# Half of the weight splits of an attention stage moved from VectorE to GpSimd, with a new order of projections and transposes

## The edit

Even units of the attention stage are subtracted by GpSimd, odd ones by VectorE (`split_odd`). On TensorE the rotary and the plain query projection become one step (`project_rope_q`) behind the first head's transposes, where only the plain one was; ahead of the first pair the rotary swap comes behind the key projections. ScalarE splits the first three units two takes ahead of the end of the mixer before, and its order within a pair changes with TensorE's; VectorE scales the previous head's gate ahead of the second mask, and multiplies it ahead of the second scaling.

```diff
--- before.py
+++ after.py
@@ -1328,13 +1328,12 @@
             in_ready = {}
             q_hi, q_lo = cqn_hi, cqn_lo
 
-            def project_rope():
+            def project_rope_q(pair):
 
                 project_split(q_hi, q_lo, 4)
-                return pn[0]
-
-            def project_q():
+                raw = pn[0]
                 project_split(q_hi, q_lo, 4)
+                return raw
 
             def swap_q(pair, raw):
                 pe.wait_ge(S("proj_taken"), raw)
@@ -1422,20 +1421,17 @@
                     ins.then_inc(S("unit_used" if end_of_unit[i] is None else "proj_done"), 1)
 
             pe.wait_ge(S("mla_lo"), DT + 2 + 4)
-            raw = project_rope()
-            project_q()
+            raw = project_rope_q(0)
+            project_k_q_k(0)
             swap_q(0, raw)
-            project_k_q_k(0)
             for pair in range(AH // 2):
                 a, b = 2 * pair, 2 * pair + 1
                 more = pair + 1 < AH // 2
                 scores(pair)
                 project_gate()
-                if more:
-                    raw = project_rope()
                 transpose_probs(a)
                 if more:
-                    project_q()
+                    raw = project_rope_q(pair + 1)
                 else:
                     project_gate()
                 values(a)
@@ -2024,6 +2020,8 @@
                 split_hi(units_ahead(int(starts[taken_n[0] + 1 + parts_done[0]])))
 
             for b, t in enumerate(OUT_ENDS + [5, 6, 7]):
+                if b == 6:
+                    split_hi(rw_end + HALVES)
                 take_and_square(mo[:, t, :], b, out_bank(t), scale=V("norm_post_2", t))
             norm_root(T2, D)
 
@@ -2037,7 +2035,6 @@
             for t in range(DT):
                 act.wait_ge(S("hg_ready"), 2 * DT + t + 1)
                 nc.scalar.activation(vg_hi[:, t, :], vg[:, t, :], ACT.Copy).then_inc(S("mla_hi"), 1)
-            split_hi(rw_end + 2)
             for b in range(2):
                 take_and_square(ckv[:, b, :], b)
 
@@ -2069,11 +2066,9 @@
                         act.wait_ge(S("cq_ready"), 2 + t + 1)
                         nc.scalar.activation(cqn_hi[:, t, :], cqn[:, t, :], ACT.Copy).then_inc(S("mla_hi"), 1)
 
-            def take_rope(pair):
+            def take_rope_q(pair):
                 split_ahead()
                 take(qr[:, pair % 2, 0, :])
-
-            def take_q():
                 split_ahead()
                 take(hin[:, 0, 0, 0:T1])
 
@@ -2118,25 +2113,22 @@
                 act.wait_ge(S("at_o_taken"), hd + 1)
                 nc.scalar.activation(om_hi[:, hd, :], om[:, hd, :], ACT.Copy).then_inc(S("mla_hi"), 1)
 
-            take_rope(0)
-            take_q()
+            take_rope_q(0)
             take_k_q_k(0)
             for pair in range(AH // 2):
                 a, b = 2 * pair, 2 * pair + 1
                 more = pair + 1 < AH // 2
                 exponential(a)
-                exponential(b)
                 if pair:
                     tanh_gate(a - 1)
+                exponential(b)
                 take_gate(a)
-                if more:
-                    take_rope(pair + 1)
+                if pair:
+                    round_out(a - 1)
                 take_pT(a)
                 tanh_gate(a)
-                if pair:
-                    round_out(a - 1)
                 if more:
-                    take_q()
+                    take_rope_q(pair + 1)
                 else:
                     take_gate(b)
                     round_out(a)
@@ -2742,13 +2734,13 @@
             n1 = p0 + len(RW_OUTS) * PAIRS
 
             n1 += 8
-            low = [rw_end]
-
-            def split_all(upto):
-
-                while low[0] < min(upto, len(unit_start)):
-                    split_lo(dve, V_, low[0], ("w_lo_even", "w_lo_odd")[low[0] % 2])
-                    low[0] += 1
+            odds = [rw_end // 2]
+
+            def split_odd(upto):
+
+                while 2 * odds[0] + 1 < min(upto, len(unit_start)):
+                    split_lo(dve, V_, 2 * odds[0] + 1, "w_lo_odd")
+                    odds[0] += 1
 
             def next_root():
 
@@ -2760,6 +2752,7 @@
                 dve.wait_ge(S("mla_hi"), n)
                 V_.tensor_tensor(lo_, full, hi.bitcast(F32), ALU.subtract).then_inc(S("mla_lo"), 1)
 
+            split_odd(rw_end + 2)
 
             next_root()
             dve.wait_ge(S("proj_taken"), n1)
@@ -2770,7 +2763,6 @@
             link(V_.scalar_tensor_tensor(out=eps_sd, in0=sd[:, :], scalar=EPS, in1=sd[:, :], op0=ALU.mult, op1=ALU.mult))
             for t in range(DT):
                 lower_rows(vg_lo[:, t, :], vg[:, t, :], vg_hi[:, t, :], t + 1)
-            split_all(rw_end + 1)
 
             sums = [4]
 
@@ -2785,29 +2777,25 @@
             mean_of(mean_v, T2, eps_sd, D)
             dve.wait_ge(S("lat_ready"), 1)
             link(V_.tensor_scalar(eps_v, mean_v, EPS, None, ALU.mult))
-            split_all(rw_end + 2)
             next_root()
             link(V_.reciprocal(rs[:, :], root_v))
-            split_all(rw_end + 3)
             mean_of(mean_k, T2, eps_v, 256)
-            split_all(rw_end + 4)
             next_root()
             link(V_.reciprocal(fac_k, root_k))
             for t in range(2):
                 V_.scalar_tensor_tensor(out=ckvn[:, t, :], in0=ckv[:, t, :], scalar=V("mla_kv_norm_2", t), in1=fac_k,
                                         op0=ALU.mult, op1=ALU.mult).then_inc(S("cq_ready"), 1)
+            split_odd(rw_end + 4)
             cosb, sinb = C("cos", T2), C("sin", T2)
             dve.wait_ge(S("swapped"), 2)
             link(V_.tensor_tensor(kr[:, 1, :], kr[:, 0, :], cosb, ALU.mult))
             link(V_.tensor_tensor(kr[:, 0, :], bank[3][:, 0:T2], sinb, ALU.mult))
             link(V_.tensor_tensor(kr[:, 1, :], kr[:, 1, :], kr[:, 0, :], ALU.add))
             V_.tensor_tensor(kr[:, 1, :], kr[:, 1, :], rs[:, :], ALU.mult).then_inc(S("kr_ready"), 1)
-            split_all(rw_end + 5)
             for t in range(2):
                 lower_rows(ckvn_lo[:, t, :], ckvn[:, t, :], ckvn_hi[:, t, :], DT + t + 1)
-            split_all(rw_end + 8)
+            split_odd(rw_end + 8)
             mean_of(mean_q[:, 0:T1], T1, eps_v[:, META:], 512)
-            split_all(rw_end + 9)
             next_root()
             link(V_.reciprocal(fac_q[:, 0:T1], root_q[:, 0:T1]))
             for t in range(4):
@@ -2815,7 +2803,7 @@
                                         op0=ALU.mult, op1=ALU.mult).then_inc(S("cq_ready"), 1)
             for t in range(4):
                 lower_rows(cqn_lo[:, t, :], cqn[:, t, :], cqn_hi[:, t, :], DT + 2 + t + 1)
-            split_all(head_unit + 2)
+            split_odd(head_unit + HALVES)
 
             def rotate_q(pair):
                 q = qr[:, pair % 2]
@@ -2878,38 +2866,35 @@
                 for half in range(2):
                     V_.tensor_scalar(h_tok[:, t, 512 * half:512 * half + 512], bank[4 + 2 * t + half][:, :], nm[:, 0, t:t + 1], None, ALU.mult)
             rotate_q(0)
-            split_all(head_unit + 4)
             for pair in range(AH // 2):
                 a, b = 2 * pair, 2 * pair + 1
                 mask(a)
                 maximum(a)
+                if pair >= 1:
+                    gate_scaled(a - 1)
                 mask(b)
                 maximum(b)
                 scaled(a)
                 if pair >= 1:
-                    gate_scaled(a - 1)
-                scaled(b)
-                if pair >= 1:
                     gated(a - 1)
                     output(a - 1)
+                scaled(b)
                 gate_scaled(a)
-                split_all(head_unit + 4 * pair + 5)
+                split_odd(head_unit + 4 * pair + 5)
                 gated(a)
                 if pair >= 1:
                     lower_out(a - 1)
-                split_all(head_unit + 4 * pair + 6)
                 output(a)
                 if pair < last:
                     rotate_q(pair + 1)
-                split_all(head_unit + 4 * pair + 7)
+                split_odd(head_unit + 4 * pair + 7)
                 lower_out(a)
-                split_all(min(head_unit + 4 * pair + 8, out_unit + HALVES))
             gate_scaled(AH - 1)
             gated(AH - 1)
             output(AH - 1)
-            split_all(out_unit + 3)
+            split_odd(out_unit + 3)
             lower_out(AH - 1)
-            split_all(out_unit + 8 + 2)
+            split_odd(out_unit + 8 + 2)
             dve.wait_ge(S("vec_loaded"), 32)
             first_out = gate_taken[AH - 1] + OUT_PARTS
             for half in range(2):
@@ -2922,7 +2907,7 @@
                 if half == 0:
                     dve.wait_ge(S("norm_sq"), SQUARES + 2)
                     V_.tensor_scalar(nm[:, 0, 2:4], nm[:, 0, 0:2], 1.0 / D, EPS, ALU.mult, ALU.add).then_inc(S("at_max"), 1)
-                    split_all(len(unit_start))
+                    split_odd(len(unit_start))
             norm_n[0] += 1
```

(9 more changed lines are left out.)

## The computation

```python
def _mla_mixer(x, pos, w_in, q_norm, w_q_up, kv_norm, w_kv_up, w_out):
    B, L, _ = x.shape
    H = MLA_HEADS                      # 16 heads, 128 + 64 (rotary), values 128
    h = x @ w_in
    c_q, c_kv, k_rope, g = jnp.split(h, [Q_LORA, Q_LORA + KV_LORA, Q_LORA + KV_LORA + QK_ROPE], axis=-1)
    q = (_rms_norm(c_q, q_norm) @ w_q_up).reshape(B, L, H, QK_NOPE + QK_ROPE)
    q_nope, q_rope = q[..., :QK_NOPE], _rope(q[..., QK_NOPE:], pos)
    kv = (_rms_norm(c_kv, kv_norm) @ w_kv_up).reshape(B, L, H, QK_NOPE + V_HEAD)
    k_nope, v = kv[..., :QK_NOPE], kv[..., QK_NOPE:]
    k_rope = _rope(k_rope, pos)
    o = _causal_block_attention(q_nope, q_rope, k_nope, k_rope, v).reshape(B, L, D_INNER)
    return (o * jax.nn.silu(g)) @ w_out
# followed by h = h + _rms_norm(m, norm_post[i])
```

## The kernel as it stood

| | |
|---|---|
| median of 3 runs | 1561.33 us (1561.25 to 1562.13) |
| the profiled execution | 1561.25 us, span 1559.4 us, granted clock 0.994 |
| TensorE busy (matmul) | 1503.5 us, 96% |
| VectorE busy | 985.0 us, 63% |
| ScalarE busy | 842.2 us, 54% |
| GpSimd busy | 50.4 us, 3% |
| chain that ended last | PE 86%, DVE 6%, ACT 5% |

### Profiler output for the unedited kernel

The page is one execution under the profiler, slowest core; times in us unless marked ns, Lnnn a source line. Parts: engine busy times, 40 slices in busy tenths (PEclk is TensorE's granted clock), DMA queues, the critical chain, the costliest instruction groups (busy, mean ns, idle before and its releaser), DMA issues.

```text
span 1559.4 us, 26786 instructions
## 1 busy us (share of the span) xinstructions
PE 1503.5 (96%) x10524; PEld 1326.2 (85%) x10524; DVE 985.0 (63%) x1881; ACT 842.2 (54%) x2044; POOL 50.4 (3%) x28
## 2 busy tenths in 40 slices
PE   7999899999999999899899999999999999999997
PEld 7598777888889999788788889888898877789986
DVE  3367468454338886687777777777777413666764
ACT  3265433444237775546566666666666424555553
POOL 1143100000000000000000000000000000000000
PEclk9999999999999999999999999999999999999999
DMA  9364323121335555413110111101111035333331
GB/s 370 119 226 138 109 88 108 58 78 55 135 135 191 188 190 189 136 59 131 55 55 29 55 55 55 55 30 54 55 55 55 28 108 206 132 109 118 126 118 45
DMA packets 25820, 167.75 MB, mean 108 GB/s; under 512 B 3680, under 2 KB 5088, under 8 KB 6112
## 3 DMA queue, kind: packets, MB, share of 16 engines
q1 hardware_dynamic: 24512, 164.93, 30.1%
q10 hardware_dynamic: 1184, 1.11, 0.2%
HBM read 164.99 MB, written 1.05 MB: 106 GB/s over the span
## 4 chain that ended last, share of the span: by engine, by line
PE 86%; DVE 6%; ACT 5%; issue 2%; DMA 1%; DVEq 0%; SPq 0%; ACTq 0%
PE bank L747 8%; PE bank L748 8%; PE bank L749 8%; PE bank L731 5%; PE bank L1090 4%; PE bank L1073 4%; PE bank L878 3%; PE bank L824 3%; PE bank L1240 3%; PE bank L1224 3%; PE bank L1103 3%; PE bank L1075 2%; PE bank L1074 2%; PE bank L761 2%; PE bank L1217 1%
## 5 line engine op out<-in xcount | busy, mean ns | idle before, releaser
L660 DVE TENSOR_TENSOR ring_lo<-ring,w_hi_rw 128x1024 fp32r<-128x1024 f32 x117 | 142.7, 1222 | 38.8 <-ACT w_hi_rw L1504 37.6
L660 DVE TENSOR_TENSOR w_lo<-ring,w_hi 128x1024 fp32r<-128x1024 f32 x80 | 100.6, 1261 | 83.4 <-ACT w_hi L1504 82.4
L1504 ACT ACTIVATE w_hi_rw<-ring 128x1024 fp32r<-128x1024 f32 x117 | 122.6, 1051 | 51.9 <-PE bank L749 30.9
L1472 ACT ACTIVATE arena<-bank 128x272 f32<-128x272 f32 (+2 forms) x165 | 66.8, 406 | 129.5 <-PE bank L749 41.7
L1073 PE MATMUL bank<-x_hi,w_hi_rw 128*128 128x272 f32 x384 | 135.0, 352 | 0.1
L1504 ACT ACTIVATE w_hi<-ring 128x1024 fp32r<-128x1024 f32 x98 | 103.1, 1056 | 19.1 <-PE bank L749 15.0
L1075 PE MATMUL bank<-x_hi,ring_lo 128*128 128x272 f32 x384 | 110.8, 288 | 0.0
L1074 PE MATMUL bank<-x_lo,w_hi_rw 128*128 128x272 f32 x384 | 110.7, 288 | 0.0
L747 PE MATMUL bank<-u_hi,w_hi 128*128 128x256 f32 x320 | 90.8, 284 | 1.4 <-DVE w_lo L660 1.4
L748 PE MATMUL bank<-u_lo,w_hi 128*128 128x256 f32 x320 | 90.5, 283 | 0.0
L749 PE MATMUL bank<-u_hi,w_lo 128*128 128x256 f32 x320 | 90.5, 283 | 0.0
(11 more groups left out here) (487 smaller groups left out, 4307.0 us busy)
## 6 DMA issues: line engine op xcount, KB each, us to landing
ring<-wstream SPq DMA_DIRECT2D x151, 1024.0 KB, 4.9
con<-consts SPq DMA_DIRECT2D x1, 2400.0 KB, 15.1
h<-xT SPq DMA_DIRECT2D x1, 1024.0 KB, 6.1
arena<-wlora ACTq DMA_DIRECT2D x1, 1024.0 KB, 4.8
out<-arena SPq DMA_DIRECT2D x4, 256.0 KB, 2.5
arena<-decays SPq DMA_DIRECT2D x2, 384.0 KB, 5.4
gain_post<-gains SPq DMA_DIRECT2D x1, 512.0 KB, 5.7
arena<-decays SPq DMA_DIRECT2D x1, 256.0 KB, 5.6
```

The source lines that it names most:

```text
L660: ops.tensor_tensor(lo, whole, hi.bitcast(F32), ALU.subtract).then_inc(S(signal), 1)
L1472: nc.scalar.activation(out, bank[i % 2][rows_, 0:n], func, **kw).then_inc(S("proj_taken"), 1)
L1504: nc.scalar.activation(hi, whole, ACT.Copy).then_inc(S("w_hi_ready"), 1)
```

## Timing with the edit

The edit cost 0.83% of the run time.

The kernel with the change takes 1573.56 us (median of 4, 1572.84 to 1577.45), against 1561.29 us for the kernel before: 0.8% slower, ratio 1.0083 with an interval of 1.0065 to 1.0100. The prediction of 1563.8 us, at most 1567.5, had the direction and a fifth of the size.

A forecast was written before the change was run, and what follows sets the result against it. The prediction took TensorE as the limit from about 1300 us on (busy 17.87 of 18.25 us per pair). Its terms, 6.8 - 3.9 - 0.4 = +2.5 us, gave 1563.8 us, between 1559.0 and 1567.5.

The forecast's parts named there:

- the direction: Whole kernel: slower, by +2.5 us; chances 0.43 slower, 0.43 within 0.2%, 0.14 faster by over 0.2%.
- a small gain: Stage start: earlier split of the first units and swap placed behind the key projections together gain perhaps 0.4 us.
- booked as nothing: Head pairs: GpSimd, at 2.5 us per subtraction and two per pair, keeps up; neither gain nor loss.
- 2.9 us were forecast for it: TensorE's new order in the pairs: 6.8 us lost at the transposes against 3.9 us gained at the projection behind them.
- The transposes' wait: First head's transposes: 0.49 us plus 0.42 us lost, 0.91 us per pair in seven, 0.42 in the last, together 6.8 us.
- The query projection's distance to the transposes: Projection behind the transposes no longer waits for the gate's copy: 1.08 us becomes 0.53, gaining 0.55 us in seven pairs, 3.9 us.
- where 0.36 was forecast: Net loss per pair in seven pairs: 0.91 us lost at the transposes against 0.55 us gained behind them.
- The strongest way to the other side: VectorE and ScalarE deliver earlier, transposes wait 0.3 us or less, stage start gives 2 us more: 1557.5 us; faster, chance 0.14.

The follow-up runs named there:

- the order alone: The changed kernel with the split late and every low part subtracted by VectorE at its old places, GpSimd subtracting nothing in this stage: 1566.02 us, ratio 1.0016.

## Review

### Why the prediction had the direction right and the size wrong

The change made the kernel 12.3 us slower (1561.29 to 1573.56 us), where +2.5 us and at most 1567.5 us were forecast. Two steps of the forecast failed. ScalarE's first split of weights, moved ahead of the end of the mixer before, stood there waiting for the weights and cost 4.2 us, where it was booked as a small gain. The subtractions on GpSimd stopped a VectorE instruction and cost 3.4 us, where they were booked as nothing.

Undone one after the other, the early split is worth 4.15 us (1573.56 to 1569.41 us) and GpSimd 3.39 us (1569.41 to 1566.02 us), and the new order that remains is 3.13 us slower than the kernel before in the same set of runs (1562.89 us), where 2.9 us were forecast for it. These add up to 10.7 us; the other 1.6 us is how much slower the kernel before itself ran in that set than beside the result. The changed kernel has no run in that set, but with one line of it in its old place it took 1573.62 us there.

1. **The early split was booked as a small gain (0.4 us together with the swap's new place); it cost 4.2 us.** This is the largest miss, and the 0.4 us had no row behind it. ScalarE was idle there before (8.4 and 7.5 us ahead of the squares of the last two output tiles), but that did not make an instruction free. The split waited 13.3 us and then 2.7 us for the weights' transfer, and the squares behind it in ScalarE's program started only when it was done (1308.79 us in place of 1297.16 us before), so the last two output tiles were squared late, the norm behind them came late, and TensorE began the stage's products 3.1 us later. With the early split put into the kernel before and nothing else changed, it took 1567.21 us against 1562.89: 4.3 us slower, with the same waits in its trace. The question that was not asked is when the split's input lands.

2. **GpSimd was booked as neither gain nor loss; it cost 3.4 us.** The forecast compared throughput only: 2.5 us for a subtraction, two to a pair, time enough. That GpSimd keeps up was right. What it left out is what VectorE can do meanwhile. Its gate scaling, with two SBUF operands, took 2.54 us in place of 0.42 when it started 0.15 us after a subtraction on GpSimd, and ended just after that. The tanh waits for the scaling, the copy of the next rotary projection stands behind the tanh in ScalarE's order, and TensorE's swap of the rotary halves waits for the copy: 0.47 us in each of seven pairs (18.96 us against 18.49), 3.3 us. With all subtractions back on VectorE the swap had no wait and the kernel took 1566.02 us against 1569.41. With GpSimd kept and that copy put ahead of the tanh, the scaling still took 2.52 us, a pair took 18.49 us and the kernel 1565.46 us. So the stop on VectorE is the cause, and within the pairs the copy is its only way to TensorE. Behind the last pair's first mask, GpSimd costs another 0.4 us (63.35 against 62.95 us), by a way that was not followed.

The Trainium skill, "SBUF — State Buffer", section "SBUF: two separate sides", says that a VectorE operation with two SBUF inputs and a GpSimd operation that reads SBUF hold the port pair they share exclusively, so that the later of them stands still until the first has finished. The trace agrees: 1457.87 plus 2.41 is 1460.28, and the scaling, alone 0.42 us long, ends 0.28 us after that.

3. **The transposes' wait was right in mechanism and nearly in size.** They now follow the gate projection directly and wait for the probabilities. The forecast was 0.91 us: 0.49 us for their new place and 0.42 us for the scaling of the previous head's gate, now between the two masks. Measured, they start 3.91 us behind the first mask, where the gate projection is done 3.09 us behind it: 0.82 us. With that scaling moved back they start 3.58 us behind it, so the two shares are 0.49 and 0.33 us. The query projection's distance to the transposes fell by 0.56 us (1.08 to 0.52 us), where 0.55 was forecast. Net, the order alone costs 0.24 us a pair (18.49 us against 18.25), where 0.36 was forecast, so 1.7 us in seven pairs, and 0.3 us in the last, where 0.42 was forecast. That the order as a whole still came near its forecast of 2.9 us is in part luck: 0.5 us of the measured 3.13 us is the swap of point 5, and 0.6 us stands in no row and within the interval (1.1 to 3.9 us). With the previous gate's scaling moved back behind the first probabilities, and its tanh behind the second exponential, a pair took 18.25 us: the 0.24 us come from that 0.42 us operation between the masks, or from the tanh moved with it, and not from where the rotary projection stands.

4. **The clock was not in the forecast.** In the profiled execution after, the first twelve products of the stage took 4.79 us instead of 2.99, at a granted clock of 0.59 between 1314 and 1318 us, and TensorE had been idle twice shortly before, 2.79 and 2.93 us. All three profiles with the early split show such a fall (4.79, 4.63 and 5.78 us). But of the five without it, where TensorE has a single wait of 2.81 us, three have the fall too (5.78, 4.57 and 4.39 us), and two have none (2.99 us each, the kernel before among them). In all runs that keep the early split the mean clock was 0.988 to 0.990; in the kernel before it lay between 0.990 and 0.994. So these 1.8 us go with the early split more surely than without it, but how much of them it causes is not settled.

5. **The later swap ahead of the first pair was booked as a part of the gain of 0.4 us; it costs about 0.5 us.** With the swap put back ahead of the key projections the kernel took 1573.62 us, which shows no difference from 1573.56 us. In the traces the query projection ahead of the first pair waits 0.73 us with the late swap and 0.30 us with the early one, and the first mask comes 0.5 us later (57.75 against 57.28 us behind the first products).

The strongest way to the other side, that relieved engines would deliver the probabilities early, did not happen: VectorE had been idle for 3.5 us ahead of each first mask, so taking subtractions off it moved no mask.

### What to carry to other kernels

Ahead of moving work into an engine's idle time, look up when its input lands and what stands behind it in that engine's order: ScalarE's idle times of 8.4 and 7.5 us were worth nothing, as the weights landed at their end or later. Work moved to GpSimd is to be judged by which two-operand VectorE instructions run beside it and who waits for them, not by whether GpSimd keeps up. Where such a collision can't be avoided, put what the critical engine needs ahead of what depends on the stopped instruction: that one reordering brought the changed kernel, with its split late, from 6.5 us above the kernel before to 2.5 us, where taking GpSimd's work away gave 3.1 us.

### What the runs showed of the hardware

- A 128x256 float32 product of two SBUF tiles on VectorE took 0.42 us alone and 2.52 to 2.54 us when it started 0.15 us behind a 128x1024 subtraction on GpSimd (2.40 us). In the changed kernel it met one in each of the seven pairs read, started 0.15 to 0.17 us behind it and ended 0.27 to 0.29 us behind its end, so it waited for the whole of it, not for a share. VectorE's busy time counts such a stop as work: 16 of these products took 23.6 us, and 6.8 us in the kernel before.
- TensorE's clock fell to its lower level, 0.50 of full speed (1.2 of 2.4 GHz), behind the same 2.81 us of idle time in three of five profiles (0.50 from 1310 to 1314 us in the one with the late split) and not in the two others (1.00). The kernel before alone ranged from 1560.6 to 1566.2 us over 39 runs, with mean clocks of 0.990 to 0.992; its fastest had 0.992 and its slowest 0.990.
